# Sums over channels in two steps: column groups of 32, a scaled copy, and a product with ones

## What was changed

For three norms the sum over channels is made in two steps. In the first, each tile is multiplied with only 32 columns of ones, and four tiles go to four column groups of TensorE: tile m to the 32 partitions of group m mod 4 of the PSUM bank. Then ScalarE copies the bank to SBUF, scaled by 1/32, and a product with the full matrix of ones sums over the partitions (32 equal rows of each group, so that the scale takes the 32 out again). In the Conformer mean the order of the queues is: TensorE makes the partial sums of the mean, then those of the group squares, and then the two last products; ScalarE makes both copies behind the squares of y.

```diff
+        part = flat(xsprod)
...
             a.wait_ge(ev["consts"], 1)
+
+            def partial(n, dst, src):
+                a.wait_ge(ev["part_mm"], n)
+                act(dst, src, ACT.Copy, scale=1.0 / 32).then_inc(ev["part_ready"], 1)
+
+            partial(1, sgt[:, 0, :], ps[:, 6, 0:T])
             a.wait_ge(ev["stat_mm"], 1)
...
                 act(ysq[:, 4 * h:4 * h + 4, 0:SEQ], yT[:, 4 * h:4 * h + 4, 0:SEQ], ACT.Square, scale=1.0 / 32
                     ).then_inc(ev["ysq_ready"], 1)
+            partial(2, part[:, 0:TN], ps[:, 0, 0:TN])
+            partial(3, flat(sgt)[:, 0:2 * SEQ], ps[:, 6, :])
             for h in range(2):
                 a.wait_ge(ev["cent_ready"], h + 1)
                 act(flat(csq[:, 4 * h:4 * h + 4, :]), flat(conv[:, 4 * h:4 * h + 4, :]), ACT.Square, scale=1.0 / 32
                     ).then_inc(ev["csq_ready"], 1)
+            partial(4, part[:, 0:TN], ps[:, 1, 0:TN])
             a.wait_ge(ev["yvar_mm"], 1)
...
-            for m in (0, 4, 1, 5, 2, 6, 3, 7):
+            for i_, m in enumerate((0, 4, 1, 5, 2, 6, 3, 7)):
                 pe.wait_ge(ev[("sq_a", "sq_v")[m // 4]], m % 4 + 1)
-                h = MM(ps[:, 6, 0:T], ones, xsq[:, m, :], start=(m == 0), stop=(m == 7))
-            h.then_inc(ev["stat_mm"], 1)
+                q = i_ % 4
+                h = MM(ps[32 * q:32 * q + 32, 6, 0:T], ones[:, 0:32], xsq[:, m, :], start=(i_ < 4), stop=(i_ >= 4), skip_group_check=True)
+            h.then_inc(ev["part_mm"], 1)
+            pe.wait_ge(ev["part_ready"], 1)
+            MM(ps[:, 6, 0:T], ones, sgt[:, 0, :], start=True, stop=True).then_inc(ev["stat_mm"], 1)
...
             for m in range(KT):
-                h = MM(ps[:, 0, 0:TN], mean_w, conv[:, m, :], start=(m == 0), stop=(m == KT - 1))
-            h.then_inc(ev["mean_mm"], 1)
+                q = m % 4
+                h = MM(ps[32 * q:32 * q + 32, 0, 0:TN], mean_w[:, 0:32], conv[:, m, :], start=(m < 4), stop=(m >= 4), skip_group_check=True)
+            h.then_inc(ev["part_mm"], 1)
             for g_ in range(GROUPS):
                 pe.wait_ge(ev["ysq_ready"], g_ + 1)
                 for m in range(4):
-                    h = MM(ps[:, 6, SEQ * g_:SEQ * (g_ + 1)], ones, ysq[:, 4 * g_ + m, 0:SEQ], start=(m == 0), stop=(m == 3))
-            h.then_inc(ev["yvar_mm"], 1)
+                    h = MM(ps[32 * m:32 * m + 32, 6, SEQ * g_:SEQ * (g_ + 1)], ones[:, 0:32], ysq[:, 4 * g_ + m, 0:SEQ], start=True, stop=True)
+            h.then_inc(ev["part_mm"], 1)
+            pe.wait_ge(ev["part_ready"], 2)
+            MM(ps[:, 0, 0:TN], ones, part[:, 0:TN], start=True, stop=True).then_inc(ev["mean_mm"], 1)
+            pe.wait_ge(ev["part_ready"], 3)
+            MM(ps[:, 6, :], ones, flat(sgt)[:, 0:2 * SEQ], start=True, stop=True).then_inc(ev["yvar_mm"], 1)
             for m in range(KT):
+                q = m % 4
                 pe.wait_ge(ev["csq_ready"], m // 4 + 1)
-                h = MM(ps[:, 1, 0:TN], ones, csq[:, m, :], start=(m == 0), stop=(m == KT - 1))
-            h.then_inc(ev["var_mm"], 1)
+                h = MM(ps[32 * q:32 * q + 32, 1, 0:TN], ones[:, 0:32], csq[:, m, :], start=(m < 4), stop=(m >= 4), skip_group_check=True)
+            h.then_inc(ev["part_mm"], 1)
+            pe.wait_ge(ev["part_ready"], 4)
+            MM(ps[:, 1, 0:TN], ones, part[:, 0:TN], start=True, stop=True).then_inc(ev["var_mm"], 1)
```

More of the change, by code:

```diff
@@ L196, in build @@
         lgT = view(acts, 5016, TN)
-        names = ("tap_added narrow_added decay_done consts x_lo x_hi vec_loaded sq_a sq_v stat_mm xr_ready uT_ready win_done gsig_ready glu_done csmp_loaded xsmp_loaded "
+        names = ("part_mm part_ready tap_added narrow_added decay_done consts x_lo x_hi vec_loaded sq_a sq_v stat_mm xr_ready uT_ready win_done gsig_ready glu_done csmp_loaded xsmp_loaded "
                  "dt_mm dt_v dt_exp dt_ready ctap_ready conv_done xtap_ready xtail_out xconv_done xs_pre xa_ready z_out "
```

## What the kernel has to compute

```python
def rmsnorm(x, g):
    r = xf * lax.rsqrt(jnp.mean(xf * xf, axis=-1, keepdims=True) + EPS)
    return (r * g).astype(x.dtype)

def layernorm(x, g, b):
    mu = jnp.mean(xf, axis=-1, keepdims=True)
    var = jnp.mean(jnp.square(xf - mu), axis=-1, keepdims=True)
    return (xf - mu) * lax.rsqrt(var + EPS) * g + b

def decoder_layer(h, ...):
    mixed = mixer_groups(rmsnorm(h, g_mix), ...)
    h = h + mixed
    h = h + moe_ffn(rmsnorm(h, g_ffn), ...)

def mixer_groups(u, ...):
    z, xbc, dt_raw, glu_in = jnp.split(u @ w_in, [...], axis=-1)
    ...                                             # SSD: y
    y = y.reshape(b, length, 2, 512) * silu(z)
    y = rmsnorm(y, g_ssd_norm)                      # over each group of 512 channels
    c = causal_dwconv(val * sigmoid(gate), ...)
    c = silu(layernorm(c, ln_conf_g, ln_conf_b))    # over 1024 channels
    return jnp.concatenate([y, c], axis=-1) @ w_out
```

## The kernel as it stood

| | |
|---|---|
| time, median of 3 | 1322.66 us (1309.21 to 1323.79) |
| profiled execution | 1309.05 us, span 1306.9 us |
| TensorE (PE) busy | 1172.1 us, 90% |
| VectorE (DVE) busy | 498.3 us, 38% |
| ScalarE (ACT) busy | 194.2 us, 15% |
| DMA, from HBM and to it | 343 GB/s over the span |
| chain that ended last | PE 56%, DMA 31%, DVE 9% of the span |

### Its profile

The page is one execution under the profiler, slowest core; times in us unless marked ns, Lnnn a source line. Parts: engine busy times, 40 slices in busy tenths (PEclk is TensorE's granted clock), DMA queues, the critical chain, the costliest instruction groups (busy, mean ns, idle before and its releaser), DMA issues.

```text
span 1306.9 us, 21199 instructions
## 1 busy us (share of the span) xinstructions
PE 1172.1 (90%) x8482; PEld 557.1 (43%) x8483; DVE 498.3 (38%) x1099; ACT 194.2 (15%) x398; POOL 4.6 (0%) x28
## 2 busy tenths in 40 slices
PE   7999678998998879999989999989999888879896
PEld 5887466985333333343333333333433333323233
DVE  2899589703423231224322232322233232323233
ACT  2123134212111010011100111100111011111011
POOL 0000000000000000000000000000000000000000
PEclk9999799998999999999999999999999999999898
DMA  9542113763399999899999899999899999999994
GB/s 395 205 164 77 60 65 125 279 257 141 143 427 425 427 428 428 344 395 429 428 429 428 332 414 429 429 427 425 335 421 428 430 428 427 429 428 428 429 428 177
DMA packets 36802, 449.21 MB, mean 344 GB/s; under 512 B 5080, under 2 KB 5592, under 8 KB 10016
## 3 DMA queue, kind: packets, MB, share of 16 engines
q1 hardware_dynamic: 35152, 446.91, 82.1%
q10 hardware_dynamic: 1616, 1.82, 0.4%
HBM read 441.48 MB, written 7.24 MB: 343 GB/s over the span
## 4 chain that ended last, share of the span: by engine, by line
PE 56%; DMA 31%; DVE 9%; issue 1%; DVEq 1%; ACT 1%; SPq 0%; ACTq 0%
DMA ring<-in_w_experts 31%; PE ps L1386 22%; PE ps L1429 8%; PE ps L1186 5%; DVE acts L679 3%; PE ps L1270 2%; PE ps L1363 2%; PE ps L1327 2%; PE ps L1162 2%; PE ps L1396 2%; PE ps L1438 2%; DVE acts L756 1%; PE ps L1261 1%; PE ps L1376 1%; PE ps L1419 1%
## 5 line engine op out<-in xcount | busy, mean ns | idle before, releaser
L1386 PE MATMUL ps<-ring,extra 128*64 128x512 f32 x1824 | 418.9, 603 | 14.4 <-DMA ring<-in_w_experts 14.4
L1025 DVE TENSOR_TENSOR acts<-ps,acts 128x528 f32<-128x528 f32 x128 | 90.6, 708 | 403.3 <-PE ps L1396 204.3
L1429 PE MATMUL ps<-ring,extra 128*32 128x256 f32 x3072 | 204.1, 401 | 43.6 <-DMA ring<-in_w_experts 42.7
L1386 PEld LDWEIGHTS ps<-ring,extra 128*64 128x64 f32 x1824 | 126.8, 137 | 260.1 <-issue 226.9
L1429 PEld LDWEIGHTS ps<-ring,extra 128*32 128x32 f32 x3072 | 90.3, 114 | 147.4 <-DMA ring<-in_w_experts 63.9
L679 DVE SCALAR_TENSOR_TENSOR acts<-acts,small 128x256 f32<-128x256 f32 x240 | 97.9, 478 | 0.7 <-ACT acts L439 0.7
L1186 PE MATMUL ps<-acts,ring 128*128 128x280 f32 (+1 forms) x320 | 75.6, 396 | 0.3 <-DVE acts L756 0.3
L1186 PEld LDWEIGHTS ps<-acts,ring 128*128 128x128 f32 x320 | 60.7, 191 | 13.4 <-issue 0.7
L1186 PE MATMUL ps<-acts,extra 128*128 128x280 f32 x256 | 62.7, 408 | 1.9 <-DVE acts L664 1.9
L1039 DVE TENSOR_SCALAR extra<-ps 128x512 f32<-128x512 f32 x32 | 22.0, 689 | 98.4 <-PE ps L1386 83.1
L1363 PE MATMUL ps<-acts 128*64 128x512 f32 (+1 forms) x228 | 56.5, 615 | 0.0
(11 more groups left out here) (286 smaller groups left out, 898.8 us busy)
## 6 DMA issues: line engine op xcount, KB each, us to landing
ring<-in_w_experts SPq DMA_DIRECT2D x192, 2048.0 KB, 22.3
ring<-in_w_in_t SPq DMA_DIRECT2D x5, 2048.0 KB, 20.9
extra<-in_w_in_t SPq DMA_DIRECT2D x4, 2048.0 KB, 13.1
ring<-in_state_t SPq DMA_DIRECT2D x8, 512.0 KB, 19.8
extra<-in_w_out_t SPq DMA_DIRECT2D x4, 1024.0 KB, 5.9
ring<-in_w_out_t SPq DMA_DIRECT2D x4, 1024.0 KB, 5.8
ring<-dtx_rows SPq DMA_DIRECT2D x8, 512.0 KB, 6.1
out_ssm_s_t<-ring SPq DMA_DIRECT2D x8, 512.0 KB, 4.8
```

The lines of the kernel that those rows point to most:

```text
L1025: TT(both, ps[:, 6:8, 0:TN], both, ALU.add).then_inc(ev["acc_done"], 1)
L1386: hs.append(MM(dst, src[:, o:o + HALF], piece(p)[:, k, 512 * h_:512 * (h_ + 1)], start=(fresh and kk == 0), stop=(kk == KT - 1), skip_grou ...
L1429: hs.append(MM(dst, src[:, o:o + QUAR], piece(p)[:, k, 256 * q:256 * (q + 1)], start=(fresh and kk == 0), stop=(kk == KT - 1), skip_group_ ...
```

## Forecast, written ahead of the run

TensorE heads the chain at the mixer's sums, but they are short. Input norm -1.5, projection +0.7 and output projection +1.4 gave about +0.6 us, below the spread of 1309 to 1324: no change, 1320 us, range 1306 to 1328.

## On the chip

Change in run time: +1.2%.

The changed kernel takes 1332.26 us in the median (1319.91 to 1334.74), the kernel before 1311.96 us beside it (1308.42 to 1323.79). The ratio is 1.0123 with a 95% interval of 1.0082 to 1.0163: about 16 us slower, which is also the distance of the two means; the medians lie 20.3 us apart. The times lie in two bands, which has to be known to read them: 60 runs of the kernel before, those beside the experiments among them, fell at 1308 to 1315 us (32 of them) or at 1321 to 1327 us (28), and of ten of the changed kernel two were at 1320 and 1324 us and eight at 1331 to 1335 us. The profile of before is one of its lower band (1309.05 us), that of the changed kernel one of its upper band (1332.91 us), so the two spans are 24.0 us apart, more than the ratio says.

A forecast was written before the change was run, and what follows sets the result against it.

The forecast's parts named there:

- A sum of eight products falls from 3.8 to about 1.1 us: Mixer's sums over channels: column-group products cost 66 ns per record of 256 elements, against 0.24 us for a full product.
- Input norm: 1.5 us gained, half of it lost again in the projection: Input norm: sums to 9.7, copy to 10.3, product to 11.4 us instead of 12.91; projection's slower start loses about half.
- The copy of the mean waits behind the squares of y, and the normalization starts 1.5 us later: Conformer mean: squares end at 224.79 us, subtraction starts at about 225.9 instead of 223.79, normalization at 233.6, 1.5 us later.
- The output projection moves by about 1.4 us: Output projection behind the mixer's normalization: starts about 1.4 us later, counted as +1.4 us in the sum.
- The end moves with the mixer's end: End of the kernel: shifts with the mixer's end, about +0.6 us, as the expert stream starts when the mixer ends.
- The strongest way to the other side: Following projections: pauses hold TensorE at the first records' slow rate, some 30 us, about 1350 us; slower by over 2%: 0.03.

## Looking back

### Why the prediction was wrong

It forecast no change, 1320 us in a range of 1306 to 1328, from a sum of +0.6 us. Measured was a loss of 1.2% (0.8 to 1.6%), about 16 us, at 1332.26 us.

**The main cause is TensorE's clock, not the work.** Cutting the sums turned a stretch in which TensorE was busy for 11.08 of 11.09 us into one where it was busy for 8.31 of 13.60 us, with a granted clock of 0.78 (full speed before), and 0.50, that is 1.2 GHz, in the sample products behind it. The whole time bears this out: the granted clock, averaged over each run, was 0.958 in 50 runs of the kernel before and 0.947 in the ten of the changed one. As an estimate from these (0.9579 and 0.9472), 0.0107 of 1330 us is 14 us, what full speed for that time would give back where nothing else holds TensorE up; the means of the times are 13 to 16 us apart, by which runs of the kernel before are taken. Two costs lie in the 16 us, the first measured, the second in part argued.

1. The mixer ends later. With the clock behind the routing held up by added products, in the kernel before and in the changed one alike, the two took 1307.99 and 1319.16 us: 11.2 us apart (9.2 by the means, and the mean clock 0.967 and 0.959). With only the three later sums in two steps the kernel was 0.56% slower (0.05 to 1.07%), with only the input norm in two steps 0.04% (-0.41 to 0.49%), which points to the later sums, though the two intervals overlap.
2. The clock can stay at half for long behind the routing: 34.1 us in the profile of the changed kernel against 10.2 us in that of the kernel before, which makes the first expert's products 3.61 instead of 1.87 us long and costs 10.2 us there (23.86 less 13.64). Before the change 28 of 60 runs took over 1320 us, some 12 us more than the rest and at a lower mean clock (0.947 to 0.957 against 0.959 to 0.968); after it, eight of ten took 1331 to 1335 us and two 1320 and 1324 us. Some 5 to 7 of the 16 us remain for this, but they lean on few runs: of the ten of the kernel before that they were compared with only three took over 1320 us, and against all 60 the means are 13.6 us apart, which leaves 2 to 4 us. That the changed kernel meets the long halving more often is likely, not shown.

The chain of waits of the changed kernel at the first expert, and of the kernel before, shows the second cost (start us, length us):

```profile
350.95 3.61 PE ps L1407 x8
354.56 1.18 PE ps L1459 x4
...
369.39 7.04 PE ps L1407 x32
```

```profile
334.35 1.87 PE ps L1386 x8
336.22 0.65 PE ps L1438 x4
...
345.53 7.04 PE ps L1386 x32
```

The long halving is not made by the change itself: the kernel before, with nothing but seven extra products ahead of the mean, had it too (34.1 us, in the slowest of ten runs), and in the two profiles where TensorE was given products in the pauses of the routing it was gone: the clock stayed at 1.00, and no run of the kernel before took over 1314 us or of the changed one over 1320. What decides between the short and the long one in an execution stays open.

Point by point:

- *A sum of eight products falls from 3.8 to about 1.1 us.* Right: 1.10 us. The Trainium skill, TensorE: Matmul & The Clock Gate, Part 3: Packing small matmuls, gives 2.38 times the speed for three column groups at 512 columns; here four groups at 264 columns gave 3.80 / 1.10 = 3.5 times.
- *Input norm: 1.5 us gained, half of it lost again in the projection.* The sums ended 1.1 us earlier, but the projection's first products ran at 671 instead of 399 ns until 18.0 us, and its first 64 records took 2.3 us more. The net was +1.0 us instead of -0.8. The mechanism was named; its size was too small by a factor of three.
- *The copy of the mean waits behind the squares of y, and the normalization starts 1.5 us later.* The wait is in the trace: partial sums done at 226.9 us, copy at 230.5 us, behind the squares. The normalization came 2.7 us later, counted from the first sum. With TensorE kept busy at these sums it came 1.7 us later, so the estimate was right for a full clock, and the other 1.0 us went with the clock: the last product of the mean alone took 1.25 us at the lower clock and 0.71 at the higher.
- *The output projection moves by about 1.4 us.* This is the step that failed: it gave the sums and all behind them the full clock. From the first sum to the first output tile the changed kernel took 20.2 instead of 14.6 us, +5.7 us: the stretch of the sums took 13.6 instead of 11.1 us, and the 32 records of the sample products 6.6 instead of 3.5 us, as the clock was at half behind the pauses. The tile itself then took 5.9 instead of 3.7 us, though kernels without these pauses had a slow first tile too (5.36 us). The sum counted engine times at the full clock and gave TensorE's idle time no price.
- *The end moves with the mixer's end.* It moved by more: 13.6 us at the mixer's end became 23.9 us at the first expert in these two profiles.
- *The strongest way to the other side, that the pauses hold TensorE at the slow rate, was put at 30 us and at 0.03.* The mechanism is what happened, but not where it was put: the clock was at half in the sample products, in part of the first output tile and behind the routing, while the stretch of output tiles behind the first took 39.11 us, as before (39.12). The cost was half of what was named; at 1.2% it did not reach the 2% that the chance was for, and the range left no room for it.

The Trainium skill, TensorE: Matmul & The Clock Gate, Part 1: The HAM clock gate, says that the throttled state is the default and activity releases it. The traces agree as far as they go: with only the later sums in two steps the sample products ran at 0.69, and at 1.00 where added products filled the pauses at the sums (2.6 us faster from the first sum to the first output tile). The sentence does not account for the 34.10 us at 0.50 behind the routing, in which the changed kernel's TensorE was busy for 30.69 us.

What stays open: 4.8 of the 13.6 us by which the mixer ends later in the profile arise between the projection and the sums, where the clock was at half for longer than before, in work that the change does not touch. With only the input norm changed 1.1 us arose there in the profile, and the times do not show them (ratio 1.0004), although that kernel runs the same work up to the sums. How much of the 4.8 us belongs to the change is not settled. Nor did the whole time show the 2.6 us that the full clock at the sums gave back: with the products that filled the pauses there it was 1322.24 us, without them 1323.52. The copy ahead of the squares was not tried.

### What to carry to other kernels

Time cut from a busy TensorE is not won where the cut leaves it waiting: count what the engine does in the gap, and price the products behind the gap at half the clock as well (here the sample products took 6.6 instead of 3.5 us). A sum that is spread over an engine with its own queue (here the copies on ScalarE) starts when that queue gets to it, not when its input is ready (3.6 us later for the copy of the mean). Where the times of one kernel lie in two bands, compare band with band, or take the cause of the bands away in both kernels, before a difference of 1% is explained.

### What the runs showed of the hardware that was not expected

- The same stage behind the routing ran at half clock for 10.2 us (the kernel before) or for 34.1 us (the same with seven extra products ahead of the mean, and the changed kernel) with the same pauses there, and at full clock with 7.6 us of added products in those pauses. That took 0.6% off the kernel before (1307.99 us, ratio 0.9938) though it only adds work.
- The granted clock reads 1.00 from the start of the trace, but projection products of the changed kernel took 671 ns until 18.0 us and 399 ns behind it; from 35.6 to 38.9 us, where the reading is 0.53, they took 674 ns in the median. So the length of a product tells the clock of the first microseconds here, and the reading does not.
